# A hybrid decoder layer on 8 cores: both attentions sum the raw x rows before V's weights, and VectorE makes every weight remainder

### What does this kernel compute?

```
h_n  = rmsnorm(x)                       # x * root(x) * gain
proj = h_n @ w_in                       # q_a k_a v_a  q_b k_b v_b, 8 heads of 64 each
o_a  = dilated_window_attention(rope(rmsnorm(q_a)), rope(rmsnorm(k_a)), v_a)   # softmax with taps
o_b  = stick_breaking_attention(q_b, k_b, v_b)
h    = x + concat(rmsnorm(o_a), rmsnorm(o_b)) @ w_out
h    = h + memory_cross_attention(rmsnorm(h), rmsnorm(mem))    # 256 memory tokens, 4 heads of 128
h    = h + peer_ffn(rmsnorm(h))         # top 16 of 128 x 128 experts for each of 8 heads: rows of u and v gathered
```

### What was edited?

What it does:

- V_B and V_A are no longer projected. For each group `mix_rows` lets the raw rows of x be the stationary operand (128 columns) and the probabilities of all 8 heads and 32 own queries the moving one (256 columns): 16 plain fp32 matmuls give x summed by probabilities, turned. ACT evicts them in four steps with the gain (`take_mix`), and `meet_values` multiplies 32 stationary columns per head with 64 raw columns of V's weights: 64 matmuls in four column groups. The roots of x go into the probabilities on ACT. The products L612 and L629, their two-sided evictions and the sums of squares by matmul with ones are replaced by `take_group` and `turn_group`.
- V's four halves leave `SPLIT`, which now has six; all six remainders are made by DVE, none by POOL. PE waits for hi and lo on their own (`w_hi_ready`, `w_lo_ready`), and `project_rows` takes its 24 matmuls in three runs of eight, the remainder last.
- The running sums over keys are four plain fp32 matmuls without hi and lo parts; ACT's `soft_hi` and DVE's `soft_lo` go.
- Orders: `ORDER` is K_B, Q_B, K_A, Q_A, K_MEM's first half, V_B, K_MEM's second, OUT0 and OUT1 (second halves), V_A, and the rest. Both mem tiles are turned before the stick-breaking scores. The roots of mem are made later on ACT. K_MEM's norm, turn and `k_memt` stand ahead of the attention's output projection instead of behind Q_MEM. 16 instead of 5 matmuls on the identity (`keep_warm`) follow the turned x.
- SP loads the constants (0.6 MB) ahead of Q_A's weights, and waits for `mem_rooted` ahead of the copies of h.

The core of the diff:

```
-SPLIT = [n for n, (u, _) in enumerate(ORDER) if u in (K_B, K_A, V_B, V_A, K_MEM)]
-DVE_LO = [PLACE[half] for half in ((K_B, 1), (K_A, 0), (V_A, 0), (V_A, 1))]
-POOL_LO = [n for n in SPLIT if n not in DVE_LO]
+SPLIT = [n for n, (u, _) in enumerate(ORDER) if u in (K_B, K_A, K_MEM)]
...
+                pe.wait_ge(w_hi_ready, SPLIT.index(n) + 1)
+                for m, (x_, w) in enumerate(((hi, hi_of(n)), (lo, hi_of(n)), (hi, lo_of(n)))):
+                    if m == 2:
+                        pe.wait_ge(w_lo_ready, SPLIT.index(n) + 1)
+                    for t in range(NT):
+                        for k in range(4):
...
+            def mix_rows(u, q, weighed, mixed_, evicted):
+                b = MIX_BANKS[u][q % 2]
+                if q >= 2:
+                    pe.wait_ge(evicted, q - 1)
+                for k in (2 * q, 2 * q + 1):
+                    for s in range(NT):
+                        ins = pe.matmul(ps[:, b, k % 2 * SEQ:][:, 0:SEQ], x_rows[:, s, k * P:(k + 1) * P],
+                                        weighed[s], start=(s == 0), stop=(s == 1))
+                ins.then_inc(mixed_, 1)
+            def meet_values(u, px, evicted):
+                for a in range(2):
+                    n = PLACE[u, a]
+                    pe.wait_ge(evicted, 2 * (a + 1))
+                    pe.wait_ge(w_loaded[n % WSLOTS], 16 * (n // WSLOTS + 1))
+                    for k in range(4):
+                        for par in range(2):
+                            for c in range(QUADS):
+                                ins = pe.matmul(ps[c * OWN:(c + 1) * OWN, BANK_OF[u], par * HD:(par + 1) * HD],
+                                                px[:, 4 * a + k, px_col(u, c, par):][:, 0:OWN],
+                                                raw_of(n)[:, k, (2 * c + par) * HD:][:, 0:HD],
+                                                start=(a == 0 and k == 0 and par == 0), stop=(a == 1 and k == 3),
+                                                skip_group_check=True)
+                    ins.then_inc(w_used, 1)
...
+            def take_mix(u, q, mixed_, px, done):
+                act.wait_ge(mixed_, q + 1)
+                for k in (2 * q, 2 * q + 1):
+                    ins = act.activation(px[:, k, :], ps[:, MIX_BANKS[u][q % 2], k % 2 * SEQ:][:, 0:SEQ], ACT.Copy,
+                                         scale=x_gain[:, k:k + 1])
+                ins.then_inc(done, 1)
```

More of the change, by code:

```diff
@@ L70 @@
 ORDER = [(u, a) for u in (K_B, Q_B, K_A, Q_A) for a in range(2)]
-ORDER += [(u, a) for u in (V_B, V_A, K_MEM) for a in range(2)]
-ORDER += [(u, a) for a in (1, 0) for u in (OUT0, OUT1)]
+ORDER += [(K_MEM, 0), (V_B, 0), (V_B, 1), (K_MEM, 1), (OUT0, 1), (OUT1, 1), (V_A, 0), (V_A, 1), (OUT0, 0), (OUT1, 0)]
 ORDER += [(u, a) for u in (Q_MEM, V_MEM, O_MEM, PEER0, PEER1, PEER2, PEER3) for a in range(2)]
@@ L342, in pair_sums, with px_col @@
                                         src[:, 1, b:b + m].unsqueeze(1).broadcast_to([P, n, m]), ALU.add)
-        def group_out(b, par):
-            rows = slice(par * HD, (par + 1) * HD)
-            return ps[rows, b, 0:8 * OWN].rearrange("p (c q t) -> p c q t", c=4, q=2)[:, :, par, :]
-        PART_OF = {Q_B: 0, Q_MEM: 0, PEER0: 0, PEER1: 1, PEER2: 0, PEER3: 1}
-        BANK_OF = {Q_B: 4, Q_A: 4, OUT0: 0, OUT1: 3, Q_MEM: 0, PEER0: 6, PEER1: 7, PEER2: 1, PEER3: 2}
-        STICK_BANK = {OUT0: 4, OUT1: 5}
+        PART_OF = {Q_B: 0, V_B: 0, V_A: 1, Q_MEM: 0, PEER0: 0, PEER1: 1, PEER2: 0, PEER3: 1}
+        BANK_OF = {Q_B: 4, Q_A: 5, V_B: 4, V_A: 1, OUT0: 1, OUT1: 5, Q_MEM: 0, PEER0: 6, PEER1: 7, PEER2: 1, PEER3: 2}
+        STICK_BANK = {OUT0: 4, OUT1: 0}
+        MEM_BANK = (6, 0)
+        TURN_BANK, SUMS_BANK = {V_B: 0, V_A: 2}, {V_B: 5, V_A: 3}
+        MIX_BANKS = {V_B: (0, 5), V_A: (2, 3)}
+        def px_col(u, c, par):
+            return (c * 2 + par) * OWN if u == V_B else (par * 4 + c) * OWN
         @block.sync
@@ L470, in project_cols, with turn_group @@
+            def turn_group(n, u):
+                pe.wait_ge(taken[u], 1)
+                turn_part(parts_sb[:, PART_OF[u], :], TURN_BANK[u]).then_inc(o_turned, 1)
+                pe.wait_ge(o_squared, n)
+                pe.matmul(ps[:, SUMS_BANK[u], 0:1], sum_parts, mean_of[:, 11 + n:12 + n], start=True,
+                          stop=True).then_inc(o_summed, 1)
             def project_cols(u, a, b):
@@ L596, in _ @@
             turn_part(q_a, 1).then_inc(qa_turned, 1)
-            project_rows(V_A, 1, 4, (x_hi, x_lo), (0,))
+            for q in range(2, 4):
+                mix_rows(V_B, q, sticks, b_mixed, pxb_ready)
             pe.wait_ge(qa_ready, 2)
@@ L606, in _ @@
             ins.then_inc(a_scores, 1)
-            project_rows(V_A, 1, 4, (x_hi, x_lo), (1,))
-            pe.wait_ge(b_stick, 1)
-            for c in range(4):
-                for s in range(NT):
-                    ins = pe.matmul(ps[:, 0, c * 2 * OWN:(c + 1) * 2 * OWN], v_b[:, s, c * P:(c + 1) * P],
-                                    stick[:, s * SEQ + c * 2 * OWN:][:, 0:2 * OWN], start=(s == 0), stop=(s == 1))
-            ins.then_inc(b_out, 1)
-            pe.wait_ge(m_lo_ready, 4)
-            project_rows(K_MEM, 0, 6, (m_hi, m_lo), (0,))
-            sums_of_squares(1, 3)
+            meet_values(V_B, pxb, pxb_ready)
+            project_rows(K_MEM, 1, 6, (m_hi, m_lo))
+            turn_group(1, V_B)
             pe.wait_ge(a_probs, 2)
@@ L850, in _ @@
             ins.then_inc(h_turned_ready, 1)
+            weights_hi(K_A, 0)
+            take_part(Q_B)
+            weights_hi(K_A, 1)
             act.wait_ge(angles, 1)
@@ L853, in _ @@
                            cossin[:].rearrange("p w t f -> p (w t f)"), ACT.Sin).then_inc(sines, 1)
-            weights_hi(K_A, 0)
-            weights_hi(K_A, 1)
             act.preload_act_table_set("natural_log_exp_and_others")
-            take_part(Q_B)
-            act.wait_ge(loaded_mem, 16)
-            for t in range(NT):
-                squares(mem_rows[:, t, :], 2 + t, D, mem_rooted, normed[:, t, :])
             act.wait_ge(qb_turned, 1)
@@ L898, in _ @@
                                ACT.Copy).then_inc(qa_ready, 1)
-            weights_hi(K_MEM, 0)
+            take_mix(V_B, 2, b_mixed, pxb, pxb_ready)
+            take_mix(V_B, 3, b_mixed, pxb, pxb_ready)
+            weights_hi(K_MEM, 1)
             for g in range(2):
@@ L1121, in _ @@
                               x_root_row[:].unsqueeze(1).broadcast_to([P, 4, SEQ]), ALU.mult).then_inc(taken[K_B], 1)
[L1122 to L1124 removed]
+            weights_lo(PLACE[K_A, 1])
             mem_lo(0)
```

303 lines of the change are left out of this document (137 added, 166 removed).

### Where does the old version spend its time?

How to read it: one execution, slowest core, us unless ns; L and a number is a source line. 1 busy time by engine, 2 the same in 40 slices (tenths; PEclk the granted TensorE clock), 3 DMA queues, 4 the chain that set the end, 5 groups by cost and what they waited for, 6 DMA issues and landing times.

```text
span 254.7 us, 3642 instructions; the slowest of 8 cores (249.4 to 254.7 us)
## 1 busy us (share of the span) xinstructions
PE 188.0 (74%) x1398; PEld 116.8 (46%) x1398; DVE 133.8 (53%) x439; ACT 66.9 (26%) x153; POOL 73.3 (29%) x57
## 2 busy tenths in 40 slices
PE   6389699988939999566995811860995919394995
PEld 5389678967736888445874610110221202020221
DVE  0498630359983530772223868898744444434532
ACT  4653673890190623121011242202000000000000
POOL 2170073470006250000000423423344344434520
PEclk9959979999977999977998895595699997978699
DMA  6999999999910883999799599999999999999950
GB/s 154 317 318 344 336 336 348 340 340 314 344 82 3 252 274 133 288 310 337 273 296 315 185 270 304 359 322 337 338 331 342 323 340 350 325 338 324 326 170 21
DMA packets 10897, 72.33 MB, mean 284 GB/s; under 512 B 1248, under 2 KB 1376, under 8 KB 2816
## 3 DMA queue, kind: packets, MB, share of 16 engines
q1 hardware_dynamic: 5984, 38.54, 46.2%
q0 software_dynamic: 4896, 33.56, 39.7%
HBM read 71.96 MB, written 0.13 MB: 283 GB/s over the span
## 4 chain that ended last, share of the span: by engine, by line
PE 38%; DMA 27%; DVE 21%; ACT 8%; issue 5%; SPq 0%; POOLq 0%; DVEq 0%; ACTq 0%
DMA room<-uv_rows,expert_i 24%; PE ps L464 13%; PE ps L752 10%; PE ps L496 4%; PE ps L484 3%; ACT w_hi L804 3%; DMA gain<-cols 3%; DVE room L1379 3%; DVE ring_lo L1033 3%; PE ps L673 2%; DVE junk L1325 1%; DVE x_lo L1039 1%; ACT m_hi L809 1%; PE ps L699 1%; PE ps L683 1%
## 5 line engine op out<-in xcount | busy, mean ns | idle before, releaser
L752 PE MATMUL ps<-room,k_memt 128*32 128x512 f32 x128 | 66.3, 681 | 32.0 <-DVE k_memt L1389 32.0
L1379 DVE SCALAR_TENSOR_TENSOR room<-room,mem_rows 128x1024 f32<-128x1024 f32 x32 | 38.6, 1223 | 32.7 <-DMA room<-uv_rows,expert_i 32.3
L752 PEld LDWEIGHTS ps<-room,k_memt 128*32 128x32 f32 x128 | 15.2, 123 | 82.6 <-issue 45.6
L436 POOL DMA_INDIRECT room<-uv_rows,expert_i x30 | 35.8, 1195 | 57.2 <-DMA room<-uv_rows,expert_i 45.4
L415 POOL TENSOR_TENSOR ring_lo<-room,w_hi 128x2048 fp32r<-128x2048 f32 x6 | 27.8, 4633 | 53.7 <-ACT w_hi L804 50.4
L464 PE MATMUL ps<-w_hi,x_hi 128*128 128x512 f32 x48 | 21.1, 440 | 5.4 <-DVE ring_lo L1033 5.4
L496 PE MATMUL ps<-room,turned 128*32 128x128 f32 x576 | 20.1, 291 | 3.4 <-DVE turned L1233 2.6
L984 ACT ACTIVATE acts<-dots 128x4 f32<-128x4 f32 (+1 forms) x9 | 1.8, 205 | 74.4 <-DVE room L1379 74.4
L464 PE MATMUL ps<-ring_lo,x_hi 128*128 128x512 f32 x48 | 20.4, 425 | 0.0
L464 PE MATMUL ps<-w_hi,x_lo 128*128 128x512 f32 x48 | 20.0, 417 | 0.0
L496 PEld LDWEIGHTS ps<-room,turned 128*32 128x32 f32 x576 | 16.9, 117 | 5.8 <-DVE turned L1233 2.8
(11 more groups left out here) (208 smaller groups left out, 265.5 us busy)
## 6 DMA issues: line engine op xcount, KB each, us to landing
room<-weights SPq DMA_DIRECT2D x32, 1024.0 KB, 14.3
x_rows<-x SPq DMA_DIRECT2D x2, 512.0 KB, 5.3
mem_rows<-mem SPq DMA_DIRECT2D x1, 1024.0 KB, 25.3
stage<-keys SPq DMA_DIRECT2D x1, 1024.0 KB, 6.8
const<-consts SPq DMA_DIRECT2D x1, 619.0 KB, 20.2
gain_row<-ffn_gain_row SPq DMA_DIRECT2D x1, 512.0 KB, 16.2
room<-uv_rows,expert_i POOLq DMA_INDIRECT x30, 8.7
x_rows<-x SPq DMA_DIRECT2D x3, 128.0 KB, 14.5
```

Of the source, the lines that this page charges most:

```text
L436: pool.indirect_dma_start(out=place, out_offset=None, in_=uv_rows, in_offset=bass.IndirectOffsetOnAxis(ap=expert_i[:, j // TOPK, j % TOPK: ...
L752: ins = pe.matmul(ps[0:OWN, 5 + i, :], spread[:, j, :], gathered[j % GSLOTS][:, D + i * 512:][:, 0:512], start=(j == 0), stop=(j == COLS - 1))
L1379: dve.scalar_tensor_tensor(row, row, 1.0, x_rep, ALU.mult, ALU.mult, accum_out=dots[:, j:j + 1]).then_inc(dots_done, 1)
```

### How long did it take before?

| | |
|---|---|
| median of 3 runs | 256.52 us (255.62 to 256.53) |
| the profiled execution | 256.53 us |
| its span, slowest core (core 4) | 254.7 us |
| spans of the other cores | 249.4 to 252.8 us |
| PE busy | 188.0 us (74%) |
| PE weight loads busy | 116.8 us (46%) |
| DVE busy | 133.8 us (53%) |
| ACT busy | 66.9 us (26%) |
| POOL busy | 73.3 us (29%) |
| DMA | 72.33 MB, mean 284 GB/s |

### Faster or slower?

Faster: a run takes 3.8% less time than it did.

The changed kernel takes 246.78 us (median of 4 runs, 244.9 to 248.21), the kernel before 256.52 us (median of 4, 255.62 to 261.26): ratio 0.9622, 95% interval 0.9513 to 0.973. Forecast were 241.7 us and 236.0 to 248.5. So the side and the range held, and of 14.8 us forecast 9.7 came. Medians are of all executions, while ratios and their intervals leave out executions in a slower state, in which cores of a die ran longer at a lower granted clock.

What follows compares the result with a forecast made beforehand. The chain through PE, DVE and ACT up to the first gather at 139.87 us was taken as the bound, the tail moving with it. 14.3 plus 1.6, minus 1.7, plus 0.6 gave 14.8 us gained: 241.7 us, range 236 to 248.5.

Steps and rivals of the forecast that it cites:

- The front, to Q_MEM: Work up to Q_MEM's start: begins at about 92.8 us instead of 107.06, 14.3 us gained, before 1.7 us off for clock.
- The low-clock term: Two new PE idle spells before 60.3 us bring one low-clock stretch of 3.4 us, costing half, 1.7 us.
- The narrow-matmul rule: In the meets: some 60 cycles overhead per matmul would put each at 3.9 us, the sum 1.0 us higher.
- the rival of loads that are not hidden: In the mix: 128-column stationary loads add to the streams, 6.7 us more, 248.4 us; chance 0.04.
- K_B at full clock: At K_B's start: eleven more identity matmuls fill PE's gap, so 16 matmuls take 1.92 us instead of 3.8.
- DVE freed from POOL: With no remainders on POOL, DVE's stalls go: about 2.4 us at 15.6 and 2.2 us at 55.
- Behind Q_MEM, 1.6 and 0.6 us: K_MEM's key turn and k_memt already done save 1.6 us before memory scores; less idle ahead gives Q_MEM 0.6 back.
- The 2.76 us I leave as it is: Ahead of the first expert scores PE stood 2.76 us with no releaser; the forecast kept this unchanged.
- Scores to gather, forecast 0: From the memory scores to the first gather: no gain or loss counted.
- most of the gain stays away, 248: Rival: K_B at low clock (+2.0), two more low stretches (+3.4), meets at upper bound (+1.0): 248 us; chance 0.15.
- The slower rival: PE stays at low clock from the gap at 55.6 us until Q_MEM, about 20 us net, 262 us; chance 0.05.
- the one in which the end doesn't move: Rival: gathers could start 15 us earlier but are held, such as by PEER2 and PEER3 weights: 256 us; chance 0.03.

Runs made afterwards that it cites:

- the two shifts of the unmended order: Changed kernel with 25 more, and with 6 more, dummy matmuls ahead of K_B, nothing else changed: 247.02 us (ratio 0.9466) and 252.38 us (ratio 0.9674).
- the first run: The changed kernel as it is, in the first comparison with the kernel before: 246.78 us, ratio 0.9622; its profiled execution took 248.21 us.
- the yardstick: The changed kernel, unaltered, run again beside the first follow-up kernels on the same chip: 247.3 us, ratio 0.951 against the kernel before.
- the bad and the good placement of the pieces: Changed kernel with 6 more (bad) or 25 more (good) dummy matmuls ahead of K_B: 252.38 us and 247.02 us.
- the mended order: Changed kernel with V_B mix quarters and half its meets moved earlier, VectorE rounding K_MEM's second half, stick ahead of K_MEM's first remainder: 241.93 us, ratio 0.9304.

### Why was the prediction right, and where it was not?

- **What bounds the kernel, and that the tail moves with the first gather:** right. From the first gather to the end it is 113.5 us before and 114.0 after.
- **The front, to Q_MEM:** right to 0.3 us (12.3 of 12.6), and that is luck: two errors cancel. The meets cost 1.97 and 2.10 us and not 3.4 each, 2.7 us less. The pauses in K_MEM's second half and ahead of OUT, 1.99 and 1.78 on core 0 (0.5 and 0.9 in the mean), were not in the walk. The low-clock term was right: the second half of the V_B mix takes 5.12 us in the mean in place of 3.61, 1.5 us where 1.7 were put. Short instructions were cheap for themselves and were paid for at the next piece.
- **The narrow-matmul rule:** a meet has half the columns of the row that it was priced by, and took half the time, 0.031 us a matmul with 64 moving columns against 0.061 with 128. The Trainium skill (TensorEngine Tiling (Array Packing), Performance Considerations) puts some 60 cycles on each matmul, so that one column costs as much as 60. The prediction made 3.9 us a meet of that, which does not follow, as 64 columns lie above the 60; and no floor shows in this trace. The mix matmuls took 0.45 us with their weight loads hidden, and the rival of loads that are not hidden fell.
- **K_B at full clock:** right, 2.17 in place of 3.78 us for the first 16 matmuls; K_A starts 3.9 us earlier in the mean and 5.2 on core 4 (4.4 forecast). With 5 dummies 1.6 us are lost in front and made up by other pauses behind, so its worth at the end stays open.
- **DVE freed from POOL:** the stall and its end were read rightly, but it was hardly on the path (0.3 us at K_A).
- **Behind Q_MEM, 1.6 and 0.6 us:** here the step fails. Where no piece ends in Q_MEM (5 dummies, and the two shifts of the unmended order), the stretch to the scores is 4.5 to 4.7 us on every core, 2.1 less than before, as the two terms said. In the changed kernel as it is a piece does end there, and its second half stands 0.8 to 2.3 us on most cores; that takes 1.6 us back. The clean gain was counted and the pause was not. Whether the keys' earlier turn is a gain of its own stays open: put back, it costs 0.7 us at the scores, and nothing at the gather, where a shorter pause may hide it.
- **"The 2.76 us I leave as it is":** this is the sentence that failed. It took a pause without a releaser for a constant of the kernel. It is the end of a piece of program that comes too late, and a change of TensorE's instructions moves all such ends: up to the first gather one pause, 2.0 us in the mean, became up to three, 2.6 us in the first run and 4.3 in the yardstick's, and one more under another name, 0.9 and 1.4 us (some 0.2 of it an ordinary wait). That is 1.5 and 3.7 us more than before, of the 3.4 and 3.5 us by which the first gather comes later than forecast (138.27 - 14.8 = 123.5 in the mean). In the first run the clock of 0.81 stands beside it: cores 2 to 5 gained 3.0 us less at the first gather than the others, 1.5 in the mean of all. These are sums of parts; no run of the changed kernel with full loads is free of pauses.
- **Scores to gather, forecast 0:** 1.4 us lost, although the pause here is shorter (0.8 us in the mean at 1231, before 2.0 at 1103). The memory mix (L675) takes 6.12 to 6.87 us on all cores but one, before 5.47 to 5.56, at a mean granted clock of 0.53 to 0.61, before 0.67 to 0.69; cores 2 to 5, with their 0.81, lose 1.7 us more in this stretch than the others. Why the low clock lies over the mix was not tried.
- **The rivals:** "most of the gain stays away, 248" is nearest to the time, but by none of its three terms in full: K_B ran at full clock, the meets at the lower bound, and the low clock behind the gaps came on six of the eight cores (6.50 us for two quarters on core 4, 3.62 on core 0), but not for two stretches more. The slower rival and the one in which the end doesn't move fell: the first gather comes 11.4 us earlier in the mean, and the tail follows. The time is 5 us over the point and inside the range, which was wide enough for a reason that I had not: that too is luck. Against later medians of the kernel before (260.16 and 261.19) the gain is 12.9 and 13.5 us, nearer to the 14.8; why that kernel took longer there is open.

### What carries over to other kernels?

Count TensorE's instructions, and not only their time: where 256 of them (127 matmul rows with loads) pass in less than about 6 us while the DMA engines are full, the next ones come late; the 6 us are an estimate from these traces. An "issue" pause in a chain is then a thing to look at: between the bad and the good placement of the pieces, 19 dummy matmuls, lie 5.4 us in the medians. But narrow dummies cost time of their own, 1.0 to 1.5 us at K_A here, and count for nothing where the program behind then waits for weights. And when a change takes waits away ahead of a queue, look for what on another engine still stands behind a late instruction; the mended order found 5 us that way.
